# A two-block transformer on one core: order of the first attention's stages, pairing of scan outputs, and step sizes taken out of the weight stream

## The edit

Four edits. (1) On each visit of the first attention, the transposes are ticked ahead of the scores. (2) The scan outputs of heads 0 to 3 of a group share one visit, and those of heads 4 to 7 another, three visits later; the remaining masks and decays move between them, and a group takes four visits fewer. (3) The step sizes leave the stream (360 units): their 1024x32 weights come by a DMA of their own, VectorE multiplies them once by the norm's gain, and eight plain fp32 matmuls against the not yet normalized `X` are spread over the four 32-column groups of TensorE. (4) VectorE multiplies that result by the norm's factor, and one fp32 matmul with a 0/1 matrix adds the four partial sums, some products later; the rest of the chain for the step sizes is as before.

```diff
-UNITS = 361
+UNITS = 360
 ...
         def advance():
-            for stage in (1, 0, 2, 3):
+            for stage in (1, 2, 0, 3):
 ...
+    tick("dtgain")
     ffn(1, 3)
 ...
-    run(gemm(w_in, KD, [("dt", 0, ("dt",))], rows=32))
+    tick("dtraw")
+    s.soon(2, "dtfold")
+    s.soon(7, "dtsum")
+    s.soon(8, "evac", ("dt",))
 ...
-        for j in range(4):
-            tick("output", g, j)
-            if j in (1, 2):
-                tick("masked", g, 2 * j + 3)
-            yield 1
-            if j < 2:
-                tick("decay", g, 6 + j)
-                tick("masked", g, 4 + 2 * j)
-            yield 1
+        tick("output", g, 0)
+        tick("output", g, 1)
+        tick("decay", g, 6)
+        tick("masked", g, 4)
+        yield 1
+        tick("masked", g, 5)
+        tick("decay", g, 7)
+        yield 1
+        tick("masked", g, 6)
+        tick("masked", g, 7)
+        yield 1
+        tick("output", g, 2)
+        tick("output", g, 3)
+        yield 1
 ...
     def tensor(e):
+        def dtraw():
+            b = take("dtraw")
+            w.wait_ge(v_ssd, "wdt")
+            for k in range(KD):
+                g = slice(32 * (k % 4), 32 * (k % 4) + 32)
+                w.wait_ge(v_res, xkey(after[4], k))
+                i = e.matmul(b[g, :], wdt[:, 32 * k:32 * k + 32], X[:, k, :], start=k < 4, stop=k >= 4, skip_group_check=True)
+            i.then_inc(*t_ssd.up("dtraw"))
+            give("dtraw", v_ssd, "dtp")
+
+        def dtsum():
+            b = take(("dt",))
+            w.wait_ge(v_ssd, "dtp")
+            e.matmul(b[0:32, :], C("fold"), dtp, start=True, stop=True).then_inc(*t_mm.up(("tile", ("dt",))))
 ...
     def vector(e):
+        def dtgain():
+            by_tile = lambda ap: ap.rearrange("p (k m) -> p k m", k=KD)
+            w.wait_ge(d_wdt, "in")
+            e.tensor_tensor(by_tile(wdt), by_tile(wdt), W("mix", 0, 8).unsqueeze(2).to_broadcast([P, KD, 32]), ALU.mult).then_inc(
+                *v_ssd.up("wdt"))
+
+        def dtfold():
+            w.wait_ge(t_ssd, "dtraw")
+            w.wait_ge(a_sq, ("factor", 4))
+            e.tensor_tensor(dtp, bank("dtraw"), FACTOR, ALU.mult).then_inc(*v_ssd.up("dtp"))
 ...
     def sync(e):
+        def dtgain():
+            w.wait_ge(v_mod, ("fma", 93))
+            e.dma_start(wdt, io["wdt"]).then_inc(*d_wdt.up("in"))
```

More of the change, by code:

```diff
@@ L48 @@
     ("ident", 128), ("heads", 2), ("one", 1), ("invf", 32), ("sgn", 1), ("half", 8),
-    ("perm", 128), ("maskA", 256), ("maskB", 128), ("maskS", 128), ("late", 512),
+    ("perm", 128), ("maskA", 256), ("maskB", 128), ("maskS", 128), ("late", 512), ("fold", 32),
 ])
@@ L78, in constants @@
     put("perm", perm)
+    put("fold", (i[:, None] % 32 == np.arange(32)[None, :]).astype(np.float32))
     put("heads", np.stack([i < 64, i >= 64], 1))
@@ L655, in program @@
     d_sums = signal("d_sums", 16)
+    d_wdt = signal("d_wdt", 16)
     d_ya = [signal(f"d_ya{i}", 16) for i in range(KD)]
@@ L769, in program @@
     dtv, dtu, dtac, ones = (slot(i) for i in (24, 25, 26, 27))
+    dtp = slot(28)
+    wdt = slot(38)[:, 0:32 * KD]
     ROW = [slot(i) for i in (7, 8)]
@@ L1186, in tensor @@
               "krope": lambda: turn_halves("k"), "kspread": kspread, "vturn": vturn, "query": query, "scores": scores, "turned": turned,
-              "values": values, "start": start, "turn": turn, "gather": gather, "dtturn": dtturn, "xrow": xrow, "bturn": bturn,
+              "values": values, "start": start, "turn": turn, "gather": gather, "dtraw": dtraw, "dtsum": dtsum, "dtturn": dtturn, "xrow": xrow, "bturn": bturn,
               "cb": cb, "state": state, "output": output}
@@ L1936, in vector @@
               "evac": evac, "kstat": lambda: head_stats("k"), "krope": lambda: rope("k"), "kspread": kspread, "query": query, "scores": scores,
-              "exps": exps, "turned": turned, "values": values, "parts": parts, "turn": turn, "gather": gather, "dtturn": dtturn,
+              "exps": exps, "turned": turned, "values": values, "parts": parts, "turn": turn, "gather": gather, "dtgain": dtgain, "dtfold": dtfold, "dtturn": dtturn,
               "xrow": xrow, "cb": cb, "state": state, "masked": masked, "output": output, "conv": conv_x, "gated": gated,
@@ L2108, in sync @@
         fma(16)
-        do = {"lower": lambda u: load() if u > 2 else None, "fma": fma, "evac": evac, "dtturn": dtturn, "decay": lambda g, h: row(8 * g + h + 1), "fetch": fetch, "final": final}
+        def dtgain():
+            w.wait_ge(v_mod, ("fma", 93))
+            e.dma_start(wdt, io["wdt"]).then_inc(*d_wdt.up("in"))
+        do = {"dtgain": dtgain, "lower": lambda u: load() if u > 2 else None, "fma": fma, "evac": evac, "dtturn": dtturn, "decay": lambda g, h: row(8 * g + h + 1), "fetch": fetch, "final": final}
         for name, *a in ticks:
@@ L2115, in program @@
     engines = tensor, scalar, vector, gpsimd, sync
-    signals = [d_in, d_pos, d_out, *d_x, *d_raw, *d_ada, *d_early.values(), d_late, *d_ya, *d_row, d_sums, t_mm, t_mod, t_norm, t_att, t_stick, t_ssd, a_cut, a_half,
+    signals = [d_in, d_pos, d_out, *d_x, *d_raw, *d_ada, *d_early.values(), d_late, *d_ya, *d_row, d_sums, d_wdt, t_mm, t_mod, t_norm, t_att, t_stick, t_ssd, a_cut, a_half,
                a_ev, a_sq, a_att, a_stick, a_ssd, v_cut, v_half, v_ev, v_mod, v_norm, v_res, v_att, v_stick, v_ssd, v_conv, p_sum,
@@ L2146, in layout @@
         "qkv_b": f["wqkv_b"][0], "wo_b": f["wo_b"][0], "w_in": w_in,
-        "dt": np.concatenate([w_in[:, 10240:], np.zeros((D, 96), np.float32)], 1),
         "w_a_out": f["w_a_out_2"][0], "w_s_out": f["w_s_out_2"][0], "w_o": f["w_o_2"][0], "up": f["w_up_2"][0],
@@ L2190, in layout @@
         "consts": constants(), "vecs": vec, "stream": stream,
+        "wdt": np.ascontiguousarray(w_in[:, 10240:].reshape(KD, P, 32).transpose(1, 0, 2).reshape(P, 32 * KD)),
     }
@@ L2195 @@
     "xT": ((D, S), F), "positions": ((P, 4), I32), "ada_w": ((2, D, 6 * D), F), "consts": ((P, NCONST), F),
-    "vecs": ((P, NVEC), F), "stream": ((UNITS, P, 1024), F),
+    "vecs": ((P, NVEC), F), "stream": ((UNITS, P, 1024), F), "wdt": ((P, 32 * KD), F),
 }
```

## The computation

```python
# first attention (16 query heads, 2 key heads, window 128, blocks of 128 queries)
s = jnp.einsum('bqkgd,bskd->bkgqs', qb, kb) * scale          # scores
p = softmax(concat([where(valid, s, -inf), sink_col]))[..., :-1]
o = jnp.einsum('bkgqs,bskd->bqkgd', p, vb)                   # values
...
# hybrid mixer: one input projection, whose last 32 columns are the step sizes
u = rmsnorm_2(h, norm_mix_w)                                 # h / rms(h) * norm_mix_w
proj = u @ w_in                                              # (512, 10272)
dt = softplus(proj[:, 10240:] + dt_bias)                     # (512, 32 heads)
...
# chunked scan, 4 groups of 8 heads, 4 chunks of 128 tokens
y_diag = einsum("bcgjls,bcsgjp->bclgjp", cb * decay_in, x_)
y_off  = einsum("bclgn,bcgjpn,bcgjl->bclgjp", cc, prev, exp(a_cum))
y = y_diag + y_off + d_skip * xh
```

## The kernel as it stood

| what | value |
|---|---|
| median of three runs | 2282.15 us |
| profiled execution: its time, its span | 2281.91 us, 2280.0 us |
| TensorE matmul busy | 2238.2 us (98%), 11006 instructions |
| VectorE busy | 1189.7 us (52%) |
| ScalarE busy | 897.2 us (39%) |
| GpSimd busy | 165.3 us (7%) |
| DMA | 259.11 MB, mean 114 GB/s |
| granted TensorE clock | 0.998 |

### Profiler output for the unedited kernel

The page is one execution under the profiler, slowest core; times in us unless marked ns, Lnnn a source line. Parts: engine busy times, 40 slices in busy tenths (PEclk is TensorE's granted clock), DMA queues, the critical chain, the costliest instruction groups (busy, mean ns, idle before and its releaser), DMA issues. The chain is left out here.

```text
span 2280.0 us, 27096 instructions
## 1 busy us (share of the span) xinstructions
PE 2238.2 (98%) x11006; PEld 1799.4 (79%) x11006; DVE 1189.7 (52%) x1642; ACT 897.2 (39%) x1446; POOL 165.3 (7%) x147
## 2 busy tenths in 40 slices
PE   7999999999999999999999999999999999999998
PEld 4767788888777777888888878887788888888886
DVE  4765755543465744333336456567752346553453
ACT  3664322223354533322234236467652224331331
POOL 2112000000100010000001001032110001000001
PEclk9999999999999999999999999999999999999999
DMA  9323555632212122232322324333233232323222
GB/s 343 135 99 106 191 207 217 216 111 93 84 65 74 47 74 93 93 102 93 101 84 90 105 91 139 117 102 111 97 105 124 86 102 85 109 88 106 93 83 84
DMA packets 82172, 259.11 MB, mean 114 GB/s; under 512 B 8800, under 2 KB 17248, under 8 KB 82048
## 3 DMA queue, kind: packets, MB, share of 16 engines
q1 hardware_dynamic: 82048, 257.38, 33.1%
HBM read 253.09 MB, written 4.26 MB: 113 GB/s over the span
## 5 line engine op out<-in xcount | busy, mean ns | idle before, releaser
L863 PE MATMUL pb<-hhi,whi 128*128 128x512 f32 x1944 | 771.6, 397 | 3.8 <-ACT hhi L1276 3.8
L865 PE MATMUL pb<-hhi,wlo 128*128 128x512 f32 x1944 | 758.1, 390 | 2.3 <-DVE wlo L1547 2.3
L867 PE MATMUL pb<-hlo,whi 128*128 128x512 f32 x1944 | 758.8, 390 | 0.0
L1547 DVE TENSOR_TENSOR wlo<-raw,whi 128x1024 fp32r<-128x1024 f32 x361 | 446.4, 1241 | 540.0 <-ACT whi L1238 539.8
L1238 ACT ACTIVATE whi<-raw 128x1024 fp32r<-128x1024 f32 x361 | 380.1, 1057 | 695.5 <-PE pb L867 675.3
L863 PEld LDWEIGHTS pb<-hhi,whi 128*128 128x128 f32 x1944 | 365.0, 188 | 90.2 <-issue 16.5
L865 PEld LDWEIGHTS pb<-hhi,wlo 128*128 128x128 f32 x1944 | 365.3, 188 | 79.4 <-DVE wlo L1547 3.1
L867 PEld LDWEIGHTS pb<-hlo,whi 128*128 128x128 f32 x1944 | 364.8, 188 | 78.9 <-DVE hlo L1644 1.1
L863 PE MATMUL pb<-ahi,whi 128*128 128x512 f32 x848 | 334.2, 394 | 1.4 <-ACT ahi L1434 0.7
L865 PE MATMUL pb<-ahi,wlo 128*128 128x512 f32 x848 | 330.2, 389 | 1.1 <-DVE wlo L1547 1.1
L867 PE MATMUL pb<-alo,whi 128*128 128x512 f32 x848 | 330.5, 390 | 0.0
(11 more groups left out here) (251 smaller groups left out, 1725.2 us busy)
## 6 DMA issues: line engine op xcount, KB each, us to landing
raw<-stream SPq DMA_DIRECT2D x361, 512.0 KB, 3.3
slab<-ada_w SPq DMA_DIRECT2D x80, 512.0 KB, 5.2
early<-ada_w SPq DMA_DIRECT2D x32, 256.0 KB, 8.2
slab<-sums SPq DMA_DIRECT2D x32, 256.0 KB, 4.1
X<-xT SPq DMA_DIRECT2D x8, 256.0 KB, 4.7
ya<-slab SPq DMA_DIRECT2D x8, 256.0 KB, 4.1
slab<-ya SPq DMA_DIRECT2D x8, 256.0 KB, 5.3
outT<-X SPq DMA_DIRECT2D x8, 256.0 KB, 2.1
```

The lines of the kernel that those rows point to most:

```text
L863: e.matmul(out, wh, hi, start=s.k == 0, stop=False)
L865: e.matmul(out, wl, hi, start=False, stop=False)
L867: i = e.matmul(out, wh, lo, start=False, stop=s.last)
L1547: e.tensor_tensor(wlo[:, u % NW, :], raw[:, u % NRAW, :], whi[:, u % NW, :].bitcast(F), ALU.subtract).then_inc(*v_cut.up(u))
```

## Expected

The prediction took TensorE, busy for 98% of the span, as the bound. Its terms, -2.3 (step sizes), -2.4 (scan entries and exits), +2.0 (scan waits) and -2.0 (attention), summed to -4.7 us: 2277.5 us, range 2273.5 to 2282.0.

## Measured

The kernel needs nearly the same time, 0.47% more.

The changed kernel takes 2291.92 us, the median of six runs (2288.96 to 2293.53), against 2280.69 us (2278.17 to 2282.71) for the kernel before. The ratio is 1.0047 with a 95% interval of 1.0037 to 1.0057: slower by about 11 us.

The account below looks back on a forecast made before the run.

Parts of the forecast that it names:

- The waits of the second scan visits: Scan, outputs of heads 4 to 7: 2 us of waiting charged in group 0, none in the other three groups.
- The first scan visits: Scan, paired outputs of heads 0 to 3 in each group: the forecast's sum held no wait for them.
- Entries and exits of the scan visits: Scan outputs: about 0.3 us for going in and out, sixteen visits become eight, 2.4 us gained.
- The step sizes: Step-size matmuls: 24 fp32r ones taking 5.5 us become nine fp32 ones taking 3.2 us, 2.3 us gained.
- The first attention: First attention: TensorE's 3.0 and 1.2 us waits for banks held by score reductions; half taken as gain, 2 us.
- The way to the other side: Scan: second output visits wait about 4 us for decays in all groups, ending near 2291 us; slower got chance 0.10.

## Review

### Why the prediction was wrong

The prediction was 2277.5 us, with a range of 2273.5 to 2282.0; the kernel took 2291.92 us, 11 us slower than before. The main cause is the scan: the second visit of paired outputs in each group comes before the masks of heads 6 and 7 are made, and TensorE, which bounds this kernel, stands still for them, 8.1 us in the four groups. (A mask is VectorE's product that makes the operand of a head's output, out of a decay that ScalarE makes from a row brought by DMA.) With the scan outputs alone put back to one pair of heads per visit, the kernel took 2280.47 us, 0.9998 of before (0.9989 to 1.0007); with the scan edit alone in the kernel before it took 2291.97 us, 1.0046 (1.0031 to 1.0061).

- *The waits of the second scan visits, charged at 2 us in group 0 and nothing in groups 1 to 3.* This step failed. Group 0 waited 2.15 us, as forecast, but groups 1 to 3 waited 2.04, 1.74 and 2.21 us. I took the late row of group 0, for which ScalarE waited 3.63 us before the change, for an effect of the spill traffic beside it. But ScalarE waited for the row of head 6 in the other groups as well, 1.73, 1.30 and 2.28 us, and the decay of head 7 ended late in all four. Timeline of ScalarE in the kernel before, the end of the decay of head 7 in group 0, then the start of head 6 and the end of head 7 in groups 1 to 3:

```profile
1428.86 0.61 ACT L1511 ACTIVATE slab<-slab 128x512 f32<-128x512 f32 x1
...
1513.12 1.28 ACT L1507 ACTIVATE slab<-slab,small 128x128 f32<-128x128 f32 x4 [1.73 <-DMA slab<-sums]
...
1519.29 0.61 ACT L1511 ACTIVATE spare<-spare 128x512 f32<-128x512 f32 x1
...
1585.17 1.28 ACT L1507 ACTIVATE spare<-slab,small 128x128 f32<-128x128 f32 x4 [1.30 <-DMA slab<-sums]
...
1591.34 0.62 ACT L1511 ACTIVATE spare<-spare 128x512 f32<-128x512 f32 x1
...
1658.58 1.28 ACT L1507 ACTIVATE slab<-slab,small 128x128 f32<-128x128 f32 x4 [2.28 <-DMA slab<-sums]
...
1664.75 0.62 ACT L1511 ACTIVATE slab<-slab 128x512 f32<-128x512 f32 x1
```

  The first outputs of the groups began at 1417.84, 1507.68, 1579.90 and 1652.10, so the decay of head 7 was done 11.6, 12.2, 12.1 and 13.3 us after them. Before, heads 6 and 7 came out 16 to 18 us after heads 0 and 1; with the change they are due 10 us after, the waits left out. The decays hardly moved with them: in the changed kernel that of head 7 ended 10.9, 11.7, 11.3 and 11.8 us after the first outputs began, and its mask 1.1 us later still. Two chains end too late. In the one that ended last in the changed kernel, the request of the row stands behind a load of the weight stream on the same queue and waits with it for VectorE, and two decays follow. Hardly shorter is the other, VectorE's own order, in which a subtraction for the weight stream comes just ahead of the masks. With the rows requested by ScalarE instead, the decays were in time, group 0 waited no more, the other three still waited 1.7 us each behind such a subtraction, and the kernel took 2286.19 us. With that and one more empty visit ahead of the second outputs these waits went too, and it took 2280.25 us, 0.9995 of before (0.9985 to 1.0005).
- *The first scan visits.* The sum had no term for them. The second output in them needs the mask of head 3, ticked just before; three groups waited 0.64 to 0.74 us, 2.0 us in all. Here too VectorE's order sets the time: in group 1 the decay of head 3 was done at 1503.35, and its mask began at 1511.42, behind a subtraction for the weight stream.
- *Entries and exits of the scan visits, 2.4 us gained.* Right: a paired visit that waits for nothing takes 3.42 us and two single ones took 3.76 us, which is 2.7 us over eight pairs. The Trainium skill, page "TensorEngine Tiling (Array Packing)", section "Tiling Modes", states that changing the tiling mode drains TensorE; these visits change from 128x128 to 128x64 tiles and back, and the trace is in keeping with that, with 0.34 us per visit removed, but no run here parts the change of tiles from the change from fp32r to fp32 that comes with it.
- *The step sizes, 2.3 us gained.* Right: eight matmuls in 1.86 us and the sum in 0.98 us replaced 5.5 us, and the stretch around them became 2.3 us shorter in all six kernels that have the edit. The Trainium skill, same page and section, states that tiles work independently; four column groups did run side by side here, eight matmuls in 1.86 us where one alone took 0.98 us.
- *The first attention, 2 us gained.* Wrong in sign. The waits for banks held by the score reductions went, but the scores and values then waited 5.4 us for ScalarE's copies of the transposes (the longest, 3.3 us, behind four exponentials in ScalarE's order) and 2.3 us for VectorE's rotation of the queries; the waits grew from 4.6 to 7.7 us. By the traces the stage became 0.9 us longer, 2.6 us where the clock fell after the longest wait. The prediction named these copies and still booked half of the waits as gain.
- *The way to the other side.* The prediction's warning was this mechanism, with 4 us in all four groups and an end near 2291 us, and it got a chance of 0.10. That its end was nearly hit is luck: the second visits waited about 2 us each and not 4, and the first visits, the restarts behind the waits, the clock and the attention made up the rest. The wait of 3.63 us for the row of head 6, which the prediction cited, was evidence for a higher chance.

The parts add up to most of the result: about +10.3 us for the scan alone, -2.3 for the step sizes and +0.9 for the attention make +8.9 us, and the measured interval runs from 8.4 to 13.0 us. In the profiled run the granted clock fell at 826, 857 and 1673 us as well. The first two stretches are of code that the change leaves alone, so these falls are not settled as its effect. The third came right behind the 2.21 us wait of the last paired visit and cost about 1.1 us in it. With the scan edit alone the clock fell there too, behind 2.45 us; with the attention's old order it did not, behind 2.60 us.

### What to carry to other kernels

When visits of side work are merged or moved up, follow the slowest operand of the last one through every queue that makes it: the DMA request's place in its issuing queue, the engine that prepares it, the mask. Do this in every group, and not only in the one with the longest wait. Read from the old trace how long after a fixed point the last operand is ready (here 11.6 to 13.3 us, and the mask still to come) and set it against the consumer's new place (10 us). When one chain is shortened, look for the next one close behind it: with the rows in time, 5.1 of the 8.1 us of waits stayed, for VectorE's order. Moving a wait from one engine's bank to another's gains nothing by itself: ask how long the new holder keeps it.

### What the runs showed of the hardware that was not expected

The granted clock of TensorE can fall by half for some 3 to 7 us in the middle of a kernel that is 98% busy. With two empty visits ahead of the second scan outputs it was 0.50 from 1524 to 1528 us (1.2 instead of 2.4 GHz), after TensorE had waited 1.24 us for GpSimd and then run short matmuls; that one visit took 6.24 us instead of 3.42 us. With rows requested by ScalarE and one empty visit, where the second outputs do not follow on such a wait, they kept the full clock. It is not regular: behind the same wait of 3.3 us in the first attention the clock fell in three of the five kernels with the new order there, and not in the other two. So a wait on TensorE can cost more than its listed length, and not every time.
